# Keeping both weight halves in DRAM, with operand buffers two deep instead of four, in a hybrid decoder layer

## The edit

Three things change together.

- The rounded halves are kept as well. The "gate" units of tile 0 and the "in" units of tile 1 also store `w_hi` to a new DRAM tensor `kept_hi`; later tiles ("in" from tile 2 on, "gate" from tile 1 on: 104 units) load `w_hi` from it instead of loading the whole unit and having ScalarE round it. The number of bytes loaded stays.
- Where a store is issued moves: before, loading unit n issued the store of unit n-3 first, then waited for unit n-4's end and store. Now it issues the stores of unit n-4 and waits for them in the same step.
- The attention operands have two buffers instead of four, and TensorE makes the scores of one level after each of the units 4 to 10, where it made two levels after each of 5, 7 and 9 and one after 10. The room goes to a buffer of its own for the state `S_s`, which shared that of `xr1`, so a wait of tile 1 falls away.

```diff
+KEEP_HI = [unit[1:] in KEPT_NO and unit[0] == (1 if unit[1] == "in" else 0) for unit in UNITS]
 LOADS_LO = [unit[0] > 0 and unit[1:] in KEPT_NO for unit in UNITS]
+LOADS_HI = [lo and not hi for lo, hi in zip(LOADS_LO, KEEP_HI)]
+HIS_MADE = list(itertools.accumulate(not loaded for loaded in LOADS_HI))
...
-        S_s = at("S_s", [P, NSEQ, 2, P], xr_at[1])
+        S_s = own("S_s", [P, NSEQ, 2, P])
...
-        opnd += [own(f"opnd{n}", [P, 2, TM]) for n in (2, 3)]
-        queries += [own(f"queries{n}", [P, 2, CM * 64]) for n in (2, 3)]
...
-            def keep_los(n):
-                for k in range(keep_next[0], n + 1):
-                    if KEEP_LO[k]:
-                        sp.wait_ge(lo_made, LOS_MADE[k])
-                        sp.dma_start(kept_lo[KEPT_NO[UNITS[k][1:]]], exact(w_lo[k % SLOTS][:, :, :])).then_inc(
-                            kept[k % SLOTS], 16)
-                keep_next[0] = n + 1
+            def keep_halves(n):
+                s, name = n % SLOTS, UNITS[n][1:]
+                if KEEP_HI[n]:
+                    sp.wait_ge(hi_made, HIS_MADE[n])
+                    sp.dma_start(kept_hi[KEPT_NO[name]], exact(w_hi[s][:, :, :])).then_inc(kept[s], 16)
+                if KEEP_LO[n]:
+                    sp.wait_ge(lo_made, LOS_MADE[n])
+                    sp.dma_start(kept_lo[KEPT_NO[name]], exact(w_lo[s][:, :, :])).then_inc(kept[s], 16)
 
             def load_unit(n):
                 unit = UNITS[n]
                 if n >= SLOTS:
-                    keep_los(n - SLOTS + 1)
+                    keep_halves(n - SLOTS)
                     sp.wait_ge(*end_tick(UNITS[n - SLOTS]))
-                    if KEEP_LO[n - SLOTS]:
+                    if KEEP_LO[n - SLOTS] or KEEP_HI[n - SLOTS]:
                         sp.wait_ge(*keeping(n - SLOTS))
                 if LOADS_LO[n]:
-                    s = n % SLOTS
-                    sp.dma_start(w_whole[s][:, :, :], source(unit)).then_inc(landed[s], 16)
-                    sp.dma_start(exact(w_lo[s][:, :, :]), kept_lo[KEPT_NO[unit[1:]]]).then_inc(landed[s], 16)
+                    s, j = n % SLOTS, KEPT_NO[unit[1:]]
+                    if LOADS_HI[n]:
+                        sp.dma_start(exact(w_hi[s][:, :, :]), kept_hi[j]).then_inc(landed[s], 16)
+                    else:
+                        sp.dma_start(w_whole[s][:, :, :], source(unit)).then_inc(landed[s], 16)
+                    sp.dma_start(exact(w_lo[s][:, :, :]), kept_lo[j]).then_inc(landed[s], 16)
                     return
...
-                for n in range(4):
+                for n in range(2):
                     opnd_cleared.did(pool.memset(opnd[n][:, :, 0:width(t)], 0.0), t, n)
...
             def one_hi(n):
-                if n < len(UNITS):
+                if n < len(UNITS) and not LOADS_HI[n]:
...
-                if t == 1 and m == 0:
-                    act.wait_ge(small_stored, 16 * 2)
...
-                if n >= 4:
-                    dve.wait_ge(*scored.at(t, n - 4))
+                if n >= 2:
+                    dve.wait_ge(*scored.at(t, n - 2))
...
-                    for level in {6: (0,), 7: (1,), 8: (2,), 9: (3,), 10: (4, 5), 11: (6,)}.get(m, ()):
-                        take_scores(t, level)
+                    if 5 <= m <= 11:
+                        take_scores(t, m - 5)
...
             def halves_ready(n):
-                if LOADS_LO[n]:
-                    pe.wait_ge(hi_made, n + 1)
+                if LOADS_HI[n]:
+                    pe.wait_ge(*landing(n))
+                elif LOADS_LO[n]:
+                    pe.wait_ge(hi_made, HIS_MADE[n])
                 else:
                     pe.wait_ge(lo_made, LOS_MADE[n])
...
-                    for level in {5: (0, 1), 7: (2, 3), 9: (4, 5), 10: (6,)}.get(m, ()):
-                        scores(t, level)
+                    if 4 <= m <= 10:
+                        scores(t, m - 4)
```

More of the change, by code:

```diff
@@ L149, in hybrid_layer @@
                  w_in_units, w_o_units, w_up_units, w_down_units, w_ple_units, w_gate_units,
-                 kept_lo, y_prompt, y_sample, pool_prompt, gla_prompt, conv_prompt, pool_sample, gla_sample,
+                 kept_hi, kept_lo, y_prompt, y_sample, pool_prompt, gla_prompt, conv_prompt, pool_sample, gla_sample,
                  conv_sample):
@@ L218, in hybrid_layer @@
         w_whole = [at(f"w_whole{s}", [P, KD, P], hi_at[s]) for s in range(SLOTS)]
-        xr_at = [region(KD * TM) for _ in range(2)]
-        xr = [at(f"xr{n}", [P, KD, TM], xr_at[n]) for n in range(2)]
-        S_s = at("S_s", [P, NSEQ, 2, P], xr_at[1])
+        xr = [own(f"xr{n}", [P, KD, TM]) for n in range(2)]
         h_hi = own("h_hi", [P, KD, TM], F32R)
@@ L350, in hybrid_layer @@
         v_turned = signal("v_turned", [chunks(t) + (TILES[t][2] > 0) for t in range(NT)])
-        opnd_cleared = signal("opnd_cleared", 4)
+        opnd_cleared = signal("opnd_cleared", 2)
         kd_gap_made, kd_decayed, cum_decayed = signal("kd_gap_made"), signal("kd_decayed"), signal("cum_decayed")
@@ L357, in hybrid_layer @@
         small_out, small_copied, masked_kd = sem("small_out"), sem("small_copied"), sem("masked_kd")
-        small_summed, small_state, small_stored = sem("small_summed"), sem("small_state"), sem("small_stored")
+        small_summed, small_state = sem("small_summed"), sem("small_state")
         out_squared, head_summed, head_rooted = signal("out_squared"), signal("head_summed", HEADS), signal("head_rooted", HEADS)
@@ L441, in keeping @@
         def keeping(n):
-            return kept[n % SLOTS], 16 * sum(KEEP_LO[k] for k in range(n % SLOTS, n + 1, SLOTS))
+            return kept[n % SLOTS], 16 * sum(KEEP_LO[k] + KEEP_HI[k] for k in range(n % SLOTS, n + 1, SLOTS))
         def tick(name):
@@ L458, in _ @@
         def _(sp):
-            keep_next = [0]
             def source(unit):
@@ L559, in _ @@
                         so = gla_sample[0].rearrange("b (d h) k v -> h k b d v", h=2)[b]
-                        sp.dma_start(so, S_s[head_rows(b), :, :, :]).then_inc(small_stored, 16)
+                        sp.dma_start(so, S_s[head_rows(b), :, :, :]).then_inc(others_stored, 16)
                 if (kind, m) == ("up", 10) and t:
@@ L594, in _ @@
             sp.wait_ge(*y_stored.at(LAST, 1))
-            sp.wait_ge(others_stored, 16 * 6)
-            sp.wait_ge(small_stored, 16 * 2)
+            sp.wait_ge(others_stored, 16 * 8)
         @block.gpsimd
@@ L947, in p_split @@
                     if t == 0:
-                        act.wait_ge(others_stored, 16 * 2)
+                        act.wait_ge(others_stored, 16 * 4)
                 p_hi_made.did(act.activation(p_hi[:, k, 0:width(t)], X[k][:, 0:width(t)], ACT.Copy), t, k)
@@ L1162, in one_lo @@
                     s, parts = n % SLOTS, parts_of(UNITS[n])
-                    dve.wait_ge(hi_made, n + 1)
+                    dve.wait_ge(hi_made, HIS_MADE[n])
                     dve.tensor_tensor(w_lo[s][:, 0:parts, :], stage[s][:, 0:parts, :], exact(w_hi[s][:, 0:parts, :]),
@@ L1232, in make_operand @@
                 dve.wait_ge(*decayed.at(t, n))
-                if n >= 4:
-                    dve.wait_ge(*scored.at(t, n - 4))
+                if n >= 2:
+                    dve.wait_ge(*scored.at(t, n - 2))
                 else:
                     dve.wait_ge(*opnd_cleared.at(t, n))
-                dve.tensor_tensor(level_view(opnd[n % 4], h, t, 0), level_view(kT, h, t, 0),
+                dve.tensor_tensor(level_view(opnd[n % 2], h, t, 0), level_view(kT, h, t, 0),
                                   level_view(gap[n % 2], h, t, 0), ALU.mult)
-                out = queries[n % 4][:, :, 0:w // 2].rearrange("p d (n h) -> p d n h", h=h)
+                out = queries[n % 2][:, :, 0:w // 2].rearrange("p d (n h) -> p d n h", h=h)
                 operands.did(dve.tensor_tensor(out, level_view(qT, h, t, 1), level_view(gap[n % 2], h, t, 1), ALU.mult), t, n)
@@ L1705, in scores @@
                             r, col = head_rows(b), 64 * (d * nc_ + c)
-                            last = pe.matmul(X[first + b][:, col:col + 64], opnd[n % 4][r, d, cols(c)],
-                                             queries[n % 4][r, d, 64 * c:64 * c + 64], start=True, stop=True)
+                            last = pe.matmul(X[first + b][:, col:col + 64], opnd[n % 2][r, d, cols(c)],
+                                             queries[n % 2][r, d, 64 * c:64 * c + 64], start=True, stop=True)
                     if small(t) and LEVELS[n] <= 4:
@@ L1710, in scores @@
                             r, col = head_rows(b), 128 * nc_ + 32 * d
-                            last = pe.matmul(X[first + b][0:NS, col:col + 32], opnd[n % 4][r, d, np_:np_ + NS],
-                                             queries[n % 4][r, d, np_ // 2:np_ // 2 + 32], start=True, stop=True)
+                            last = pe.matmul(X[first + b][0:NS, col:col + 32], opnd[n % 2][r, d, np_:np_ + NS],
```

(4 more changed lines are left out.)

## The computation

```python
def decoder_layer(x, p, pool_buf, gla_state, conv_buf, start, ...):
    h = rmsnorm(x, g_pre_mix)
    z, q, k, v, glow, og = jnp.split(h @ w_in, SPLIT_IDX, axis=-1)          # w_in: 1024 x 2064
    gk = jax.nn.log_sigmoid((glow @ w_gk2 + b_gk2)) / GLA_GATE_NORMALIZER
    pool_out, pool_new = pool_mixer(z, pool_buf, start, w_pool, pool_scale)
    gla_out, gla_new = gla_mixer(q, k, v, gk, og, gla_state, gla_norm)       # gated linear attention
    mix = jnp.concatenate([pool_out, gla_out], axis=-1) @ w_o                # 1024 x 1024
    x = x + rmsnorm(mix, g_post_mix)
    f, conv_new = conv_ffn(rmsnorm(x, g_pre_ffn), conv_buf, w_up, w_conv, b_conv, w_down)
    x = x + rmsnorm(f, g_post_ffn)
    x = x + (p @ w_ple) * jax.nn.sigmoid(x @ w_ple_gate)                     # w_ple_gate: 1024 x 1024
    return x, pool_new, gla_new, conv_new
```

## Where the time went without the edit

| what | value |
|---|---|
| median of 3 runs | 2610.65 us |
| the profiled execution | 2609.59 us, span 2607.8 us |
| TensorE busy | 2563.5 us, 98% |
| VectorE busy | 1578.0 us, 61% |
| ScalarE busy | 1354.5 us, 52% |
| of that, `w_hi` from `w_whole` | 126.7 us, 120 instructions |
| moved by DMA | 415.95 MB, mean 159 GB/s |
| written to HBM | 22.89 MB |

### One profiled run, no edit

One profiled execution on the slowest core, in us unless ns is written; L12 is line 12 of the kernel. 1 busy time (PEld: TensorE's weight loads), 2 busy tenths in 40 slices (PEclk: granted clock), 3 DMA queues, 4 the chain that ended last, 5 costly groups with the idle time before them and its releaser, 6 DMA issues.

```text
span 2607.8 us, 41355 instructions
## 1 busy us (share of the span) xinstructions
PE 2563.5 (98%) x16538; PEld 2504.1 (96%) x16538; DVE 1578.0 (61%) x2525; ACT 1354.5 (52%) x2156; POOL 171.0 (7%) x504
## 2 busy tenths in 40 slices
PE   7989999999999999999999999999999999999998
PEld 6989999999999999999999999999999999999997
DVE  5668755566665456665545566554556654547854
ACT  4455554565444456544445654444565444566554
POOL 3200100100000010000001000000100000100000
PEclk9999999999999999999999999999999999999999
DMA  7435546444434644443464444346444444755565
GB/s 214 138 106 179 160 142 219 146 162 142 152 120 124 208 146 162 146 154 122 121 208 146 162 146 153 126 119 209 144 162 150 141 126 125 268 177 193 190 179 196
DMA packets 123108, 415.95 MB, mean 159 GB/s; under 512 B 12863, under 2 KB 21223, under 8 KB 122919
## 3 DMA queue, kind: packets, MB, share of 16 engines
q1 hardware_dynamic: 122918, 413.32, 48.2%
HBM read 390.38 MB, written 22.89 MB: 158 GB/s over the span
## 4 chain that ended last, share of the span: by engine, by line
PE 94%; ACT 2%; DVE 2%; DMA 1%; issue 0%; SPq 0%; DVEq 0%; ACTq 0%
PE G L1647 29%; PE G L1649 29%; PE G L1648 29%; PE X L1706 2%; PE X L1640 2%; PE X L1643 1%; DMA w_lo<-kept_lo 1%; PE X L1761 1%; PE X L1833 1%; PE X L1776 0%; ACT w_hi L735 0%; DVE w_lo L1164 0%; PE G L1640 0%; PE X L1685 0%; DMA stage<-in_w_up_units_dram 0%
## 5 line engine op out<-in xcount | busy, mean ns | idle before, releaser
L1647 PE MATMUL G<-h_hi,w_hi 128*128 128x384 f32 (+2 forms) x3264 | 1067.5, 327 | 17.7 <-DVE w_lo L1164 7.8
L1649 PE MATMUL G<-h_lo,w_hi 128*128 128x384 f32 (+2 forms) x3264 | 1050.7, 322 | 0.0
L1648 PE MATMUL G<-h_hi,w_lo 128*128 128x384 f32 (+2 forms) x3264 | 1050.7, 322 | 0.0
L735 ACT ACTIVATE w_hi<-stage 128x1024 fp32r<-128x1024 f32 (+1 forms) x492 | 510.6, 1038 | 398.9 <-DMA stage<-in_w_up_units_dram 236.8
L1164 DVE TENSOR_TENSOR w_lo<-stage,w_hi 128x1024 fp32r<-128x1024 f32 (+1 forms) x492 | 588.1, 1195 | 161.3 <-ACT w_hi L735 160.7
L1647 PEld LDWEIGHTS G<-h_hi,w_hi 128*128 128x128 f32 x3264 | 616.8, 189 | 23.3 <-issue 10.2
L1648 PEld LDWEIGHTS G<-h_hi,w_lo 128*128 128x128 f32 x3264 | 617.0, 189 | 1.6 <-issue 0.2
L1649 PEld LDWEIGHTS G<-h_lo,w_hi 128*128 128x128 f32 x3264 | 616.3, 189 | 0.0
L1647 PE MATMUL G<-y_hi,w_hi 128*128 128x384 f32 (+2 forms) x1056 | 346.3, 328 | 0.0
L1649 PE MATMUL G<-y_lo,w_hi 128*128 128x384 f32 (+2 forms) x1056 | 339.6, 322 | 0.0
L1648 PE MATMUL G<-y_hi,w_lo 128*128 128x384 f32 (+2 forms) x1056 | 339.5, 321 | 0.0
(11 more groups left out here) (234 smaller groups left out, 2677.4 us busy)
## 6 DMA issues: line engine op xcount, KB each, us to landing
stage<-in_w_up_units_dram SPq DMA_DIRECT2D x264, 512.0 KB, 3.5
w_lo<-kept_lo SPq DMA_DIRECT2D x120, 512.0 KB, 4.5
stage<-in_w_down_units_dram SPq DMA_DIRECT2D x96, 448.0 KB, 3.3
w_whole<-in_w_in_units_dram SPq DMA_DIRECT2D x80, 512.0 KB, 3.6
stage<-in_w_o_units_dram SPq DMA_DIRECT2D x48, 512.0 KB, 3.5
stage<-in_w_down_units_dram SPq DMA_DIRECT2D x48, 512.0 KB, 3.5
w_whole<-in_w_gate_units_dram SPq DMA_DIRECT2D x40, 512.0 KB, 3.6
kept_lo<-w_lo SPq DMA_DIRECT2D x24, 512.0 KB, 5.2
```

Source lines behind the costliest of these rows:

```text
L735: act.activation(w_hi[s][:, 0:parts, :], whole[:, 0:parts, :], ACT.Copy).then_inc(hi_made, 1)
L1647: pe.matmul(ps[:, 0:w], l_hi, r_hi[:, 0:w], start=start, stop=False)
L1648: pe.matmul(ps[:, 0:w], l_lo, r_hi[:, 0:w], start=False, stop=False)
L1649: return pe.matmul(ps[:, 0:w], l_hi, r_lo[:, 0:w], start=False, stop=stop)
```

## A guess before measuring

TensorE was taken to set the end, busy 98% of the span. The terms were summed as -3 + 6 + 2 + 7 + 9 + 2 = +23 us; the prediction was 2632 us, between 2612 and 2655.

## Timing with the edit

Run time went up by 1.3%.

The changed kernel takes 2646.05 us (median, 2643.8 to 2649.27), against 2611.18 us for the kernel before on the same chip: a ratio of 1.0133, 95% interval 1.0115 to 1.015, or 35 us slower (30 to 39). The profiled execution has a span of 2642.8 us, 35.0 us longer than before. ScalarE's busy time fell by 101 us to 1253.9 us (104 roundings less), and 12.6 MB more were written to HBM (35.48 instead of 22.89 MB).

What follows compares the result with a forecast made beforehand.

Steps and rivals of the forecast that it cites:

- The direction: Whole kernel: slower, with a chance of 0.76, against 0.15 for the same and 0.09 for faster.
- split scores: TensorE's scores, one level at a time, three pairs a tile, six tiles: about 6 us more.
- what the ring hides: Tile 1's stores: sixteen rounds of about 6.8 us lag by about 18 us, the ring's lead hides about 11, 7 lost.
- ScalarE's relief: 104 roundings, about 110 us of ScalarE work, go; TensorE hardly waits for it, so perhaps 3 us come back.
- operands not ready: A score that follows one unit sooner may find its operand unready: 2 us allowed.
- The gate units, which store twice: The eight gate units store twice, 1 MB: 9 us lost.
- Tile 0's "in" units: Their stores lose their early issue: 2 us lost.
- The other side: Ring hides every store, freed ScalarE ends waits for `ple` and some for `w_lo`, operands on time: about 2607 us.

## Afterwards

### Why the prediction was right in its direction, and where its terms were wrong

The prediction was 2632 us, slower by 21, in a range of 2612 to 2655; 2646.05 us was measured, slower by 35. Its own terms add up to 23 us, not 21; nothing in it says where the 2 us went. The direction, the two causes (stores and split scores) and the range held. Two terms were mis-sized, in opposite directions, and how the stores' delay reaches TensorE was not as it was thought.

**The main cause of the 35 us** is that SyncE issues a store of weight halves behind the load before it and waits for its landing in the same step, before the next load, while `w_hi` is stored too. With the issue moved one step ahead and all else as in the changed kernel, the time fell from 2646.05 to 2607.12 us (below: the kernel with early stores). The bytes are not the cause: they are the same in both kernels, and tile 1's "in" units, the worst stage, took 111.1 us in one and 90.3 us in the other, where 269 GB/s were moved instead of 212. The Trainium skill, "DMA: Bandwidth & Descriptors", Rules for kernel authors, says for overlapping a DMA with compute to issue it early and wait on its semaphore late, so that the fixed setup cost overlaps; these two runs agree in the direction, by 39 us.

**The step that failed: what the ring hides.** The prediction put a round of load and store at about 6.8 us, let sixteen rounds lag by 18 us in tile 1's "in" units, and let the ring's lead hide 11 of these, a figure for which it gave no source; 7 us were left. Only twelve of the sixteen stores stand ahead of loads of "in" units. Their rounds took 7.5 us in the mean (from the load issued at 417.37 us to that at 507.38), against a pace of 5.53 us a unit, so these loads fall behind by about 12 x (7.5 - 5.53) = 24 us. Beside the kernel with early stores the stage lost 111.1 - 90.3 = 20.8 us, three times the term: about 3 us were hidden. Two things that the prediction left out are in it.

First, the lead was counted to TensorE's need of the weights, but ScalarE needs them sooner. Its program rounds unit n+2 at the head of step n, and works in order. For the loads of these roundings it waited 4.7 us in this stage of the kernel before, and 56.5 us after the change (what it waited for; total us, times, longest us):

```profile
ACT w_hi L735 <- DMA w_lo<-kept_lo: 4.7, 5, 1.5
```

```profile
ACT w_hi L736 <- DMA w_lo<-kept_lo: 56.5, 14, 6.1
```

ScalarE in tile 1's "in" units after the change (start us, us, engine, line, operation; in brackets its idle time before and what ended it):

```profile
438.45 1.06 ACT L736 ACTIVATE w_hi<-w_whole 128x1024 fp32r<-128x1024 f32 x1 [5.86 <-DMA w_lo<-kept_lo]
...
440.60 0.47 ACT L810 ACTIVATE qT<-G 128x384 f32<-128x384 f32 x1
...
484.46 1.06 ACT L736 ACTIVATE w_hi<-w_whole 128x1024 fp32r<-128x1024 f32 x1 [6.14 <-DMA w_lo<-kept_lo]
...
486.64 0.57 ACT L832 ACTIVATE v_tok<-G 128x512 f32<-128x512 f32 x1
```

and the same copy of `qT` in the kernel before:

```profile
429.79 0.49 ACT L811 ACTIVATE qT<-G 128x384 f32<-128x384 f32 x1 [1.54 <-PE G L1649]
```

For 5.86 us ScalarE waits for a unit two units ahead of the one whose result it has to copy, and the copy of `qT`, which the scores need, stands behind it. The unit of `qT` had ended at 435.73 us, so the copy comes 4.9 us late; before the change it came 0.04 us after its unit (ended at 429.75 us). What TensorE then waits for is named `queries`, written by VectorE: neither is the cause. The longest wait of the stage, 6.42 us for `v_tok`, follows the same pattern: the copy of `v_tok` stands behind a rounding for which ScalarE waited 6.14 us. So does the third, 3.5 us under `issue`: TensorE's next product comes at 507.97 us, and a copy that it needs, `kd_tok`, ended at 507.87, behind a wait of 5.20 us. No wait of TensorE in this stage ended with a weight half; the weights of the unit that followed the longest wait had been rounded 10 us before TensorE took them up.

Second, the waits slow TensorE's clock. Its products around the first of these waits, and the one that ends the longest:

```profile
439.56 0.34 PE L1648 MATMUL G<-h_lo,w_hi 128*128 128x384 f32 x1
443.25 2.83 PE L1705 MATMUL X<-queries,opnd 64*128 64x64 f32 x24 [3.35 <-DVE queries L1239]
446.00 0.69 PE L1646 MATMUL G<-h_hi,w_hi 128*128 128x384 f32 x1
446.49 0.52 PE L1647 MATMUL G<-h_hi,w_lo 128*128 128x384 f32 x1
...
487.36 0.66 PE L1646 MATMUL G<-h_hi,w_hi 128*128 128x384 f32 x1 [6.42 <-ACT v_tok L832]
```

The 24 score products take 2.83 us instead of 1.49, and a weight product 0.52 us instead of 0.33 to 0.34. The granted clock of the stretch behind the wait is 0.50, the 1.2 GHz level, and 1.00 before it:

```profile
420.00:440.00 20.00, 19.90 (x113) 18.92 (x111) 4.80 (x9) 7.19 (x13) 0.00 (x0) 1.00 0.69 214
443.20:449.90 6.70, 6.66 (x37) 6.57 (x38) 2.75 (x5) 2.62 (x5) 0.00 (x0) 0.50 0.71 222
```

The Trainium skill, "TensorE: Matmul & The Clock Gate", What's actually happening, calls the throttled state the default, which activity releases; the trace agrees, with 0.50 behind 3.35 us of idleness and 1.00 in the kernel with early stores, which hardly waits here. Of the 20.8 us, 96.59 - 89.57 = 7.0 us are slower products and 14.5 - 0.8 = 13.8 us waits. Part of this may belong to the split scores: the wait for `queries` comes after unit 4, where the kernel before made no scores yet.

**The second mis-sized term: ScalarE's relief.** The prediction gave it 3 us, since TensorE's list of waits named ScalarE with little. The kept `w_hi` alone, with the stores issued early and the scores and buffers as before, made the kernel 13.1 us faster (ratio 0.995, 0.9933 to 0.9966). In the tiles 2 to 4 it is 0.83 us each, ahead of the first ple unit. In the kernel before the chain of waits goes there through

```profile
955.11 0.94 ACT w_hi L735
...
956.07 1.28 ACT L1039
...
958.06 1.49 ACT out_sq L863
959.55 0.38 ACT ple L956
...
959.98 0.44 PE G L1647
```

with a rounding (0.94 us) ahead of the others. TensorE's six waits for `ple` in the kernel before, 5.0 us in all, became one of 1.0 us. The larger part, 8.6 us, came behind tile 5's "in" units, where the kernel with `w_hi` alone took 300.1 us instead of 308.7: 3.2 us in tile 4's ple and gate units, 3.6 us in tile 5's ple units, 1.2 us in its gates and 0.6 us in its "up" units. In tile 5's ple units of the kernel before, ScalarE's order is at work again: a copy stands behind a rounding that waits for its load, and TensorE waits for the copy, `ple_last`.

```profile
2564.46 1.06 ACT L735 ACTIVATE w_hi<-w_whole 128x1024 fp32r<-128x1024 f32 x1 [1.90 <-DMA w_lo<-kept_lo]
```

```profile
2565.84 0.39 PE L1647 MATMUL G<-p_hi,w_hi 128*128 128x256 f32 x1 [1.82 <-ACT ple_last L956]
```

From 2567.1 to 2570.4 us the clock is then 0.50. With `w_hi` loaded these units have no such wait and a clock of 1.00 (6.2 us instead of 9.7). So the waits that TensorE's list puts down to ScalarE show only a part of what the relief is worth; the slower clock behind them is on no such list.

**The terms that held.** The split scores were put at 6 us of products and 2 us for operands not ready; alone they cost 8.1 us (5.7 to 10.4). In each of the tiles 2 to 4 that is 1.1 us of products and 0.76 us of waiting; but the waiting is for the banks whose sums VectorE turns into `A`, and not for operands, so the 2 us came out for another reason than the one given. The gate units, which store twice, were put at 9 us. Tile 0's gates 3 to 7 and the "up" units behind them lost 8.3 us, and nothing with the stores issued early. The 3.2 us of the first ple unit and the gates 0 to 2 belong to the "in" units' stores, four of which stand ahead of these loads: the first store of a gate unit is issued only at 537.88 us, when that ple unit has ended. With them the "in" units' stores cost 24 us, where 7 were put. Tile 0's "in" units were put at 2 us; the late issue of the `w_lo` stores alone cost 4.7 us (2.3 to 7.3) in the whole kernel, and no run shows in which stage.

By stages of the two profiled executions, 24.0 + 8.3 us for the stores, 8.4 for the scores, 6.0 more in tile 0 (not explained, and within what it varies) and 11.7 back are 35.0 us. The total came nearer than its terms by luck: about 16 us too little for the stores of the "in" and gate units met about 9 us too little for the relief.

**The other side**, about 2607 us if the ring hid every store, is close to what the kernel with early stores measured, 2607.12 us. Its terms fit less well: it counted on TensorE's waits for `ple` and some of those for `w_lo` to end. Those for `ple` fell from 5.0 to 1.0 us, those for `w_lo` only from 9.2 to 8.4, and the scores cost 8 us. What decided was the issue of the stores, one line of code.

### What to carry to other kernels

When a slot of a ring is stored before it is loaded again, issue the store as soon as its data are made and wait for it at least one step later: here the same 512 KB stores cost nothing that way in tile 1, and 21 us in one stage when issued and awaited in one step. Count a prefetch's lead to the first engine that waits for it in program order, not to the one that uses it last, and add the clock's price to a wait of some us: here 7.0 us of slower products came with 13.8 us of waits. Change one thing at a time: here a part worth 13 us and two that cost 5 and 8 us alone came to 35 us slower together.

### What the runs showed of the hardware that was not expected

A single-file round of a 1 MB load and a 512 KB store took mostly 7.1 to 7.4 us, about 215 GB/s, while the same transfers with each store's wait moved a step away reached 269 to 275 GB/s at a DMA share of 0.81. A wait of 3.35 us on TensorE was followed by 0.50 of the clock for 6.7 us, during which TensorE was busy for 6.66 us. In tile 5's ple units of the kernel before, a wait of 1.82 us was followed by 0.50 from 2567.1 to 2570.4 us.
